# One decoder step on one core: low-rank products before the three RWKV projections, the preparation beside them, and sample pages loaded ahead of keys

## What was changed

- `shift` and the r, k, v order go: `low_rank` comes first. DVE makes xx tile by tile and mixes w and a right behind each tile; PE multiplies w's and a's first products tile by tile as they come, w into PSUM rows 0 to 63 and a into rows 64 to 127; the second products of w and a stand in the two halves of the rows; g follows. Behind that DVE mixes g, k, r and v into slots of their own. SP loads the low-rank weights and then the first two weight tiles of the projections.
- One stage `rwkv_projections` takes the place of the three `project` stages, `rwkv_prepare` and `rwkv_scale`: 24 tiles (k, then r, then v) through a ring of two, each loaded when the tile two before it is done. Beside them DVE and ACT do the preparation. The head sums of squares go into 16 rows (`headsel`), one clamp, one root and one reciprocal over 16 x 520 follow, and `headback` spreads them to 128 rows. POOL copies all 128 pages and does nothing else. There are no warm-up products.
- The bonus is multiplied by g and joined with `lnb` in that stage; `rwkv_finish` has one `scalar_tensor_tensor` and one `tensor_tensor` a tile where it had two `scalar_tensor_tensor`.
- Slots and scratch areas behind it move; the sample vectors leave in two DMAs in place of one.
- In `sample_attention` the two page groups of a unit are loaded ahead of its keys.

The diff, cut to its core:

```diff
+    sel = np.zeros((P, 30)); sel[0:HD, 14] = 1; sel[HD:P, 15] = 1
+    put("headsel", sel)
+    back = np.zeros((NH, KT, P))
+    for h in range(NH):
+        back[h, h // 2, HD * (h % 2):HD * (h % 2) + HD] = 1
+    put("headback", back.reshape(NH, -1))
...
+    mixed = {"w": c.slot(3), "a": c.slot(4), "g": c.slot(5), "k": c.slot(6), "r": c.slot(3), "v": c.slot(4)}
+    ring = [c.work[:, 6272 + 1024 * u:7296 + 1024 * u].rearrange("p (k n) -> p k n", n=P) for u in range(2)]
+    def load_tile(sp, t):
+        m = t % KT
+        sp.dma_start(ring[t % 2], weight[t // KT][:, :, P * m:P * m + P]).then_inc(tile_in[t % 2], 16)
...
+            for k in range(KT):
+                pe.wait_ge(wa_mixed, k + 1)
+                for s in range(2):
+                    mm(c.pair[0][0:HD, s, :], first_w[:, k, :], mixed["w"][:, k, span(s)], start=(k == 0), stop=(k == KT - 1))
+                    last = mm(c.pair[0][HD:P, s, :], first_a[:, k, :], mixed["a"][:, k, span(s)], start=(k == 0),
+                              stop=(k == KT - 1))
+            last.then_inc(wa_first, 1)
+            pe.wait_ge(wa_hidden, 2)
+            for m in range(KT):
+                x = 2 * ((m + 1) % 2)
+                if m >= 2:
+                    pe.wait_ge(second_out, 2 * (m - 1))
...
+            nc.vector.tensor_scalar(xx[:, :, 0:1], xn[:, :, 0:1], -1.0, None, ALU.mult)
+            tt(xx[:, :, TP:NT], xx[:, :, TP:NT], xn[:, :, TP:NT], ALU.subtract)
+            for k in range(KT):
+                tt(xx[:, k, 1:TP], xn[:, k, 0:TP - 1], xn[:, k, 1:TP], ALU.subtract)
+                dve.drain()
+                mix("w", k)
+                mix("a", k).then_inc(wa_mixed, 1)
+            for k in range(KT):
+                last = mix("g", k)
+            last.then_inc(g_mixed, 1)
+            for k in range(KT):
+                mix("k", k)
+            dve.wait_ge(wa_first, 1)
+            for name in ("r", "v"):
+                for k in range(KT):
+                    mix(name, k)
...
+            sp.dma_start(keep, table("keep")).then_inc(constants_in, 16)
+            sp.dma_start(to_head, table("headsel")).then_inc(constants_in, 16)
+            for n in range(2):
+                sp.dma_start(of_head[n], table("headback", NH)[:, 512 * n:512 * n + 512]).then_inc(constants_in, 16)
+            for t in range(2, NTILES):
+                sp.wait_ge(done, t - 1)
+                load_tile(sp, t)
+
+        @block.gpsimd
+        def _(pool):
+            c.copy_pages(pool, range(NB * NPG))
...
+            def tile(t):
+                x, m = source[t // KT], t % KT
+                pe.wait_ge(tile_in[t % 2], 16 * (t // 2 + 1))
+                if t >= 2:
+                    pe.wait_ge(moved, t - 1)
+                for k in range(KT):
+                    for s in range(2):
+                        last = mm(c.pair[t % 2][:, s, :], ring[t % 2][:, k, :], x[:, k, span(s)], start=(k == 0),
+                                  stop=(k == KT - 1))
+                last.then_inc(done, 1)
+
+            def sum_squares(k):
+                pe.wait_ge(squared, k + 1)
+                for s in range(2):
+                    last = mm(c.pair[2][0:NH, s, :], to_head[:, 14 - 2 * k:30 - 2 * k], square[k % 2][:, span(s)],
+                              start=(k == 0), stop=(k == KT - 1))
+                last.then_inc(summed, 1)
+
+            def spread_inverse(k):
+                pe.wait_ge(inverted, 1)
+                if k >= 2:
+                    pe.wait_ge(keyed, k - 1)
+                for s in range(2):
+                    last = mm(c.pair[3 - k % 2][:, s, :], of_head[k // 4][:, P * (k % 4):P * (k % 4) + P],
+                              inverse[:, span(s)], start=True, stop=True)
+                last.then_inc(spread, 1)
+
+            def sum_bonus(k):
+                pe.wait_ge(weighed, k + 1)
+                if k == 0:
+                    pe.wait_ge(keyed, KT)
+                if k >= 2:
+                    pe.wait_ge(bonus_out, k - 1)
+                for s in range(2):
+                    last = mm(c.pair[2 + k % 2][:, s, :], c.headones, bonus[:, k, span(s)], start=True, stop=True)
+                last.then_inc(bonus_in, 1)
+
+            pe.wait_ge(constants_in, 64)
+            for t in range(NTILES):
+                tile(t)
+                if 1 <= t < KT + 1:
+                    sum_squares(t - 1)
+                if KT + 1 <= t < 2 * KT + 1:
+                    spread_inverse(t - KT - 1)
+                if t >= 2 * KT + 1:
+                    sum_bonus(t - 2 * KT - 1)
+            sum_bonus(KT - 1)
...
+            def growth(k):
+                if k == 0:
+                    act.wait_ge(squared, KT)
+                if k >= 2:
+                    act.wait_ge(used, k - 1)
+                nc.scalar.activation(grow[k % 2], cum[:, k, prompt], ACT.Exp)
+                nc.scalar.activation(shrink[k % 2], cum[:, k, prompt], ACT.Exp, scale=-1.0).then_inc(grown, 1)
+
+            for m in range(KT):
+                move(m)
+                act.wait_ge(decays, m + 1)
+                nc.scalar.activation(ends[:, m, :], ends[:, m, :], ACT.Exp)
+                nc.scalar.activation(w[:, m, :], w[:, m, :], ACT.Exp).then_inc(decayed, 1)
+            for m in range(KT):
+                move(KT + m)
+                if m == 0:
+                    act.wait_ge(clamped, 1)
+                    nc.scalar.activation(inverse, inverse, ACT.Sqrt).then_inc(rooted, 1)
+                growth(m)
+            for m in range(KT):
+                move(2 * KT + m)
...
+            dve.wait_ge(constants_in, 64)
             for k in range(KT):
+                ts(w[:, k, :], w[:, k, :], NLOG, None, ALU.mult)
+                ts(factor[k % 2], a[:, k, :], -1.0, c.vec("ka", k), ALU.add, ALU.mult)
+                dve.drain()
+                nc.vector.tensor_tensor_scan(cum[:, k, prompt], keep, w[:, k, prompt], 0.0, ALU.mult, ALU.add)
+                dve.drain()
+                nc.vector.tensor_copy(ends[:, k, :], cum[:, k, CH - 1:TP:CH])
+                tt(w[:, k, prompt], cum[:, k, prompt], w[:, k, prompt], ALU.subtract).then_inc(decays, 1)
+                dve.wait_ge(moved, k + 1)
+                ts(kk[:, k, :], k_[:, k, :], c.vec("kk", k), None, ALU.mult)
+                stt(k_[:, k, :], factor[k % 2], 1.0, k_[:, k, :], ALU.add, ALU.mult)
+                if k >= 2:
+                    dve.wait_ge(summed, k - 1)
+                dve.drain()
+                tt(square[k % 2], kk[:, k, :], kk[:, k, :], ALU.mult).then_inc(squared, 1)
+            dve.wait_ge(summed, KT)
+            ts(halves(inverse), c.pair[2][0:NH], 1e-24, None, ALU.max).then_inc(clamped, 1)
+            dve.wait_ge(rooted, 1)
+            nc.vector.reciprocal(inverse, inverse).then_inc(inverted, 1)
             for k in range(KT):
+                dve.wait_ge(moved, KT + k + 1)
+                stt(bonus[:, k, :], r[:, k, :], c.vec("rk", k), k_[:, k, :], ALU.mult, ALU.mult).then_inc(weighed, 1)
+                dve.wait_ge(spread, k + 1)
+                tt(halves(kk[:, k, :]), halves(kk[:, k, :]), c.pair[3 - k % 2], ALU.mult).then_inc(keyed, 1)
+                dve.wait_ge(grown, k + 1)
+                dve.drain()
+                tt(r[:, k, prompt], r[:, k, prompt], grow[k % 2], ALU.mult)
+                tt(a[:, k, :], a[:, k, :], kk[:, k, :], ALU.mult)
+                dve.wait_ge(decayed, k + 1)
+                stt(w[:, k, prompt], kk[:, k, prompt], -1.0, w[:, k, prompt], ALU.mult, ALU.mult)
+                dve.drain()
+                tt(k_[:, k, prompt], k_[:, k, prompt], shrink[k % 2], ALU.mult)
+                tt(a[:, k, prompt], a[:, k, prompt], shrink[k % 2], ALU.mult).then_inc(used, 1)
             for k in range(KT):
+                dve.wait_ge(moved, 2 * KT + k + 1)
+                dve.wait_ge(bonus_in, k + 1)
+                tt(halves(bonus[:, k, :]), c.pair[2 + k % 2], halves(v[:, k, :]), ALU.mult).then_inc(bonus_out, 1)
+                dve.drain()
+                stt(bonus[:, k, :], bonus[:, k, :], c.vec("lnb", k), g[:, k, :], ALU.add, ALU.mult)
...
-                    nc.vector.scalar_tensor_tensor(o[:, j, :], normed[:, j, :], c.vec("lnw", j), bonus[:, j, :],
+                    nc.vector.scalar_tensor_tensor(o[:, j, :], normed[:, j, :], c.vec("lnw", j), g[:, j, :],
+                                                   ALU.mult, ALU.mult)
                     dve.drain()
-                    nc.vector.scalar_tensor_tensor(o[:, j, :], o[:, j, :], c.vec("lnb", j), g[:, j, :],
+                    nc.vector.tensor_tensor(o[:, j, :], o[:, j, :], bonus[:, j, :], ALU.add)
...
             for u in range(UNITS):
+                load_pages(2 * u + 4)
+                load_pages(2 * u + 5)
                 if u + 2 < GROUPS:
                     load_keys(u + 2)
-                load_pages(2 * u + 4)
-                load_pages(2 * u + 5)
                 if 8 <= u < 10:
```

(38 more changed lines are left out.)

278 lines of the change are left out of this document (117 added, 161 removed).

## The program it belongs to

```python
xx = prev - xn
xr, xw, xk, xv, xa, xg = (xn + xx * mu[i] for i in range(6))
r = xr @ w_r; k = xk @ w_k; v = xv @ w_v
w_log = -softplus(-(w0 + tanh(xw @ w1) @ w2)) - 0.5
a = sigmoid(a0 + (xa @ a1) @ a2)
g = sigmoid(xg @ g1) @ g2
kk = k * k_k; kk = kk / max(sqrt(sum_head(kk * kk)), 1e-12)
k = k * (1 + (a - 1) * k_a)
decay = exp(-exp(w_log))
# state recurrence over tokens gives o, normed per head with gn_w, gn_b
o = o + sum_head(r * k * r_k) * v
return (o * g) @ w_o
```

## The kernel as it stood

| what | value |
|---|---|
| median of 3 runs | 2798.35 us |
| the profiled execution | 2799.37 us |
| its span, first to last instruction | 2797.7 us |
| PE busy | 2165.5 us (77%) |
| DVE busy | 957.4 us (34%) |
| ACT busy | 499.0 us (18%) |
| POOL busy | 506.2 us (18%) |
| mean granted TensorE clock | 0.876 of full |

### Profiler output for the unedited kernel

One profiled execution on the slowest core, in us unless ns is written; L12 is line 12 of the kernel. 1 busy time (PEld: TensorE's weight loads), 2 busy tenths in 40 slices (PEclk: granted clock), 3 DMA queues, 4 the chain that ended last, 5 costly groups with the idle time before them and its releaser, 6 DMA issues. The chain is left out here.

```text
span 2797.7 us, 44940 instructions
## 1 busy us (share of the span) xinstructions
PE 2165.5 (77%) x17469; PEld 1433.2 (51%) x17469; DVE 957.4 (34%) x1713; ACT 499.0 (18%) x1123; POOL 506.2 (18%) x562
## 2 busy tenths in 40 slices
PE   3999521799848489996866968878889996499994
PEld 2787410799736433333755745544445565433333
DVE  4101597444272212222122156643335412212123
ACT  0001220122210011110000025543334300111110
POOL 0332132222010133332000033310000000223331
PEclk8999755899959589997986969999999998599997
DMA  1885001300011669991332120034545652489962
GB/s 41 261 257 168 4 0 67 128 4 4 7 30 30 216 253 380 377 366 70 83 92 62 39 81 2 2 121 143 159 142 171 215 157 62 171 347 375 379 272 96
DMA packets 240020, 407.96 MB, mean 146 GB/s; under 512 B 56418, under 2 KB 193923, under 8 KB 213820
## 3 DMA queue, kind: packets, MB, share of 16 engines
q1 hardware_dynamic: 193900, 350.05, 35.1%
q0 software_dynamic: 38656, 50.83, 5.7%
q10 hardware_dynamic: 7264, 4.36, 0.5%
HBM read 499.44 MB, written 79.44 MB: 207 GB/s over the span
## 5 line engine op out<-in xcount | busy, mean ns | idle before, releaser
L394 PE MATMUL banks<-slots,work 128*128 128x260 f32 x1920 | 431.6, 388 | 11.6 <-DMA work<-in_rw_wv 2.6
L394 PEld LDWEIGHTS banks<-slots,work 128*128 128x128 f32 x1920 | 370.5, 193 | 71.7 <-issue 13.4
L1515 PE MATMUL banks<-slots,work 128*64 128x512 f32 x1536 | 342.6, 599 | 0.5 <-DMA slots<-in_moe_wup,overflow_weight_rows 0.2
L2454 PE MATMUL banks<-slots 128*128 128x508 f32 x512 | 250.9, 605 | 8.7 <-ACT work L2554 7.4
L1515 PEld LDWEIGHTS banks<-slots,work 128*64 128x64 f32 x1536 | 106.4, 138 | 203.0 <-issue 201.7
L1541 PE MATMUL banks<-slots,work 128*64 128x512 f32 x768 | 175.3, 598 | 3.6 <-DVE work L1593 3.6
L2525 DVE COPY slots<-banks 64x256 f32<-64x256 f32 x256 | 109.3, 427 | 193.9 <-PE banks L2359 189.6
L1227 POOL DMA_INDIRECT expert_lists<-work x20 | 19.5, 977 | 712.9 <-DVEq L238 707.4
L905 PE MATMUL banks<-slots 64*64 64x64 f32 x3840 | 138.3, 223 | 5.8 <-DMA small<-in_consts 4.6
L905 PEld LDWEIGHTS banks<-slots 64*64 64x64 f32 x3840 | 133.3, 139 | 7.0 <-DMA small<-in_consts 4.7
L1579 DVE TENSOR_TENSOR work<-work,banks 128x256 f32<-128x256 f32 x48 | 29.2, 607 | 306.8 <-ACT work L1561 306.8
(11 more groups left out here) (380 smaller groups left out, 2973.1 us busy)
## 6 DMA issues: line engine op xcount, KB each, us to landing
slots<-in_moe_wgate SPq DMA_DIRECT2D x64, 1024.0 KB, 14.8
slots<-in_moe_wup SPq DMA_DIRECT2D x64, 1024.0 KB, 17.0
slots<-in_moe_wdown SPq DMA_DIRECT2D x64, 1024.0 KB, 12.8
sample_cache_rows<-in_cache_kv POOLq DMA_DIRECT2D x128, 256.0 KB
slots<-in_cache_kv SPq DMA_DIRECT2D x256, 128.0 KB, 2.3
slots<-sample_cache_rows SPq DMA_DIRECT2D x32, 512.0 KB, 5.8
slots<-sample_cache_rows SPq DMA_DIRECT2D x64, 256.0 KB, 5.9
slots<-expert_result_rows SPq DMA_DIRECT2D x8, 1024.0 KB, 7.7
```

The source lines that it names most:

```text
L394: last = nc.tensor.matmul(c.pair[u][0:out_rows, s, :], ring[u][:, k, :], x[:, k, HALF * s:HALF * s + HALF], start=(k == 0), stop=(k == kt ...
L1515: last = mm(c.bank[v][SEAT * j:SEAT * j + SEAT, :], xt[v][:, k, SEAT * j:SEAT * j + SEAT], weights.gate_up_of[2 * s + j][:, k], start=(k = ...
L2454: last = mm(HIDDEN[:, 0:KVH * NCMP_S], s.w1[:, u // NB, j, :], s.xt[u % 2][:, :, j % 8, first:first + NCMP_S], start=(j == 0), stop=(j == 15))
```

## Measured

Run time went down by 5.5%.

Changed kernel: median 2640.53 us over 4 runs (2638.89 to 2652.36); the kernel before, on the same chip, 2799.05 us over 4 runs (2790.52 to 2801.12). The ratio is 0.9454, with a 95% interval of 0.9433 to 0.9476. The forecast was 2649 us, in a range of 2632 to 2677.

The account below looks back on a forecast made before the run. PE was taken to bound one half of seven stages and DVE the other, in turn, with late page loads in the attention. Savings of 15.2 + 112.1 + 22.2 = 149.5 us gave 2649 us, range 2632 to 2677.

Parts of the forecast that it names:

- Low-rank stage, 47.0: The new low-rank stage takes 47.0 us where `shift` and `low_rank` took 62.2: 15.2 us less.
- half clock: In the low-rank stage, PE's g and second products run at half clock: 46 becomes 56 us, total 2658; chance 0.1.
- Projection stage, 199.0: The merged projection stage takes 199.0 us where the old stages took 311.1: 112.1 us less.
- The 24 pairs at 0.88: In the projection stage, 24 pairs of products for head sums, spread and bonus cost PE 0.88 us each, 21.1 together.
- The ring, 2.0: In the projection stage, PE waits 2 us in all for weight loads issued two tiles ahead, between 0 and 4.
- Cover: In the projection stage, DVE's 90 us and POOL's copies, ending at about 150 us, stay hidden beside PE.
- Edits at nothing: The second sample-vector DMA, `rwkv_finish`, larger constants and moved slots cost nothing; 0.3 us if the DMA isn't hidden.
- Attention, 22.2: In the sample's attention, pages ahead of keys remove 16 page waits: 22.2 us less, bounds nothing to 26.
- The ring outrun: In the projection stage, weight loads of 11 to 12 us make PE wait 20 to 30 us more, 2670 to 2680; chance 0.15.
- DVE and POOL: In the projection stage, each page issue waits for a DVE operation: 41 us more, total 2690; chance 0.08.
- Page order gives nothing: In the sample's attention, the ring of three page groups is late, not their place in the list: 2671; chance 0.07.
- Slower: Projection weight loads landing after 22 us eat the whole gain; at 23 us the total is 2811; chance 0.01.

Follow-up runs that it names:

- run 7: The changed kernel with PE waiting for the four constant loads after its second projection tile, not before the first: 2641.25 us.
- run 6: The changed kernel with head sums written into, and spread from, 128 PSUM rows in place of 16: 2644.42 us.
- run 3: The changed kernel with each projection weight tile loaded one tile later, only when the tile just before it is done: 2782.31 us.
- run 1: The changed kernel with a unit's keys loaded ahead of its two page groups again in the sample's attention: 2674.72 us.
- run 11: The changed kernel with an unused reciprocal and clamp over 128 rows added to DVE in each of the 8 k tiles: 2642.9 us.
- run 2: The kernel before with only the new order, pages ahead of keys, in the sample's attention: 2771.1 us.
- run 4: The changed kernel with one more long DVE tensor_scalar (128 x 2080, unused result) in each of the 8 k tiles: 2643.92 us.

## Review

### Why the prediction was right, and where it was off

**What bounds it.** Right: PE and DVE had each bounded one half, and side by side PE is what remains, busy for 196.6 of 202.5 us.

**Low-rank stage, 47.0.** Measured 46.6. The tanh starts 18.8 us after the stage's start (forecast 18.5), the sigmoids after 21.3 (21.2), the one of g's hidden layer after 37.6 (37.4), the last copy after 45.6. Nothing was undone here by itself; only the total and these points stand for the working. One wait wasn't in it: PE's first product stood until 7.3 us for a weight load, and PE still caught up with DVE. The rival "half clock" came in part. In six profiles of the changed stage it lasts 46.5 us, with a granted clock of 0.87 or 0.88. In the other five it lasts 48.3 or 48.4, with 0.81: the clock falls some 18 us in, just ahead of the tanh.

**Projection stage, 199.0.** Measured 202.5. Constants 4.0: the wait was 4.5, of which 0.95 belong to the meeting of the engines (run 7). Products 168.2: right. The 24 pairs at 0.88 are the step that was mis-sized: 0.88 holds in the v part alone, and the k and r parts take 8 x 0.30 + 8 x 0.39 = 5.5 us more (run 6). I had counted that a product with 16 rows streams as many columns as a full one, which holds, and not that PE changes its shape twice around each pair. The ring, 2.0: measured 0, my lower end. Against landings of 6.1 to 7.8 us (run 3) it has 1 us and more to spare, least at the first of its loads. It isn't far away all the same: in run 1, with the same projection stage, just that load took 9.4 us and PE waited 1.5 us for it. Clock 1.7: run 7 gives 1.5, the first tile's 8.8 us less 7.3. The terms sum to 4.5 + 168.2 + 21.1 + 5.5 + 1.7 + 1.6 + 0.35 = 203.0.

**Cover.** Right: DVE is busy 4.5 us in a k tile (4.6 forecast) and could take 3.8 more (run 11), and hardly more than that. POOL's last copy went out at 153 us of the stage (150 forecast). But that DVE's sum for the stage, 88.4 us, met the forecast's 90 is luck. The 90 came from DVE's busy time of the old stages alone and left out the 24 multiplications that POOL hands over, some 17 us at 0.69 each. It also held 22 us in which DVE was slowed beside these same multiplications: 22 of its operations took 0.8 to 1.1 us longer than the same ones elsewhere. In the timeline of `rwkv_prepare` before, one DVE operation without and with one of POOL's beside it:

```profile
312.37 0.48 DVE L613 TENSOR_SCALAR slots<-slots,parameters 128x520 f32<-128x520 f32 x1
...
322.17 1.36 POOL L669 TENSOR_TENSOR slots<-slots,work 128x520 f32<-128x520 f32 x1 [82.05 <-DVE work L640]
322.30 1.51 DVE L613 TENSOR_SCALAR slots<-slots,parameters 128x520 f32<-128x520 f32 x1
```

In the new stage POOL only issues copies, and none of DVE's operations is stretched like that. So handing POOL's work to DVE cost DVE nothing on balance.

**Edits at nothing.** Larger constants and moved slots: right. The stage of the sample's vectors was 1.9 us shorter, and all of it lies ahead of its DMAs (10.3 us before, 8.5 after; from the first store to the next load it is 5.4 in both). PE is busy there for 8.6 us before and 6.1 after with the same 48 products, at a granted clock of 0.73 and 0.97. Before, that stage followed one in which PE had nothing to do, and after, one in which it is busy to the end. In run 2, which leaves the RWKV stages as they were, it is 0.73 again. So the second DMA cost nothing, and the clock is the likely cause; no experiment took it by itself.

**Attention, 22.2.** The mechanism was right in every part: SP's 66.8 us gone, the 16 waits gone, the group-3 wait left at 6.6. The size was not: 30.3 us, above my bound of 26. The step that failed took the named waits as the cost of waiting; only the bound had a hand-off behind each. What was left out is the 0.25 us behind each (16 of them, 4 us) and two stretches at the lower clock (1.64 us each, 3.3). 22.2 + 4 + 3.3 is 29.5, against 30.3, or 28.6 and 29.1 by the two other profiles of the changed kernel (402.0 and 401.5 us). The clock's part is a reading of windows in two kernels with the waits and two without; it wasn't tried by itself.

**Rivals.** The ring outrun: no; in the ten profiles with this ring PE waited for a weight load once, 1.5 us. DVE and POOL: DVE does hold POOL, for parts of an issue, and it is absorbed (run 4). Page order gives nothing: refuted from both sides (runs 1 and 2). Half clock in the low-rank stage: in part, 1.9 us in five of eleven profiles and not 10. Slower: its landing of 22 us was never near (and by its own terms L = 23 gives 2812 us, not 2811).

**The total.** 157.4 us less instead of 149.5: 8.1 from the attention, 0.4 from low-rank, 1.9 from the sample's vectors, 1.0 scatter, minus 3.5 from the projections.

### What to carry to other kernels

In a queue that issues in order, a load goes ahead of any load whose buffer comes free later; look for an issuing engine that stands long at a semaphore that isn't that of the late load. Put the time saved by removing waits above the sum that the wait view names: add the unnamed part of each (0.25 us here), and look in the windows for stretches of lower clock that come with the waits (here behind two of 16). When work moves from one engine to another, look first whether the two slow each other where they are: here DVE lost 22 us beside the work that it then took over. When small-shaped products are put between large ones, narrowing them has a price: here each narrow pair cost 0.3 to 0.4 us of PE, the bound, and the one reciprocal in place of eight was to be had with full rows too.

### What was not expected of the hardware

- Two fp32 products of 260 columns in a 128x16 shape between 128x128 ones make a tile 8.19 us, in a 16x128 shape 8.28, and in the full shape 7.89. The narrow products keep the pace of 0.22 us; the loss is at the two changes of shape.
- A tile's 16 products of 260 columns (32 records) behind 5.5 us of waiting took 9.6 to 10.1 us instead of 7.0 (granted clock 0.72 to 0.75), so a wait of 5.5 us cost some 8; behind 2.7 us they took 9.8 to 10.0, so that one cost 5.4 (run 3).
- A page copy's issue on POOL, caught by a 1.24 us tensor_scalar of DVE, ended 0.12 us after it and took 0.87 us instead of 0.52, without a change in the cadence of 1.14 us. The longest took 1.52 us, and the next one came 0.4 us late.
- The other way round, a tensor_scalar of DVE (128x520) took 1.51 us instead of 0.48 beside a multiplication of POOL, and 21 other operations 0.8 to 1.1 us more than alone.
- A 512 KB weight load started its products 6.1 to 7.8 us after its issue with POOL's copies beside it in eight of nine cases, where the group's median before was 9.0 us for r and 6.3 for v. What the 9.0 was made of stays open.
